# A decoder layer's mixer stage: another order of its steps, row loads in halves, and one of five value splits moved to GpSimd

### What does this kernel compute?

```python
def ssd(xh, dt, a, bm, cm, h0):                      # q = 128 tokens per chunk, 8 chunks
    ...
    cum = jnp.cumsum(dtc * a.reshape(g, r), axis=2)
    seg = cum[:, :, :, None] - cum[:, :, None, :]
    decay = jnp.exp(jnp.where(causal, seg, -jnp.inf))
    cb = jnp.einsum('bcign,bcjgn->bcijg', cc, bc)
    y_diag = jnp.einsum('bcijgr,bcjgrp->bcigrp', cb[..., None] * decay * dtc[:, :, None], xc)
    to_end = jnp.exp(cum[:, :, -1:] - cum) * dtc
    states = jnp.einsum('bcjgn,bcjgr,bcjgrp->bcgrpn', bc, to_end, xc)
    ...                                              # h_prev: state carried from chunk to chunk
    y_off = jnp.einsum('bcign,bcigr,bcgrpn->bcigrp', cc, jnp.exp(cum), h_prev)
    return (y_diag + y_off).reshape(b, s, nh, hp), h_last.reshape(b, nh, hp, D_STATE)

def dilated_branch_sample(q, k_all, v_all, rel_bias, window, dil):   # 3 branches, then merged
    ...
    logits = jnp.einsum('bthd,btjhd->bthj', q, kg, preferred_element_type=jnp.float32) * ATTN_SCALE
    logits = jnp.where(valid[None, :, None, :], logits + bias[None, None], -jnp.inf)
    m = jnp.max(logits, axis=-1, keepdims=True)
    pr = jnp.exp(logits - m)
    den = jnp.sum(pr, axis=-1)
    o = jnp.einsum('bthj,btjhd->bthd', pr, vg.astype(jnp.float32)) / den[..., None]
    return o, m[..., 0] + jnp.log(den)
```

### Which lines change?

- Rows of cumulative sums are loaded in two halves (8 heads each) with a semaphore for each; the first half of chunk n + 2 is issued ahead of the keys, once the first half of the inner products of chunk n is done.
- TensorE turns the first half of the next x before the first product with the values, the second after the second product (in the first iteration: as before, and after the new values).
- ScalarE casts tile 0, then does the first exponential and the first segment, then casts tiles 1 and 2, then the second segment (it was: three casts, exponential, two segments).
- VectorE weighs the first half of the next x ahead of the split of tile 3, and the second between the splits of tiles 3 and 4.
- From n = 1 on GpSimd makes the split of tile 2 (`split_v` in its program, counted by a semaphore of its own), between `new_bias` and `place`; VectorE's is left out. `splits` gives the counts that TensorE waits for.

```diff
@@ -1532,7 +1532,7 @@
         cb = misc_ps[:, 2 * P:4 * P].rearrange("p (g t) -> p g t", g=2)
         mixed = Mixed()
 
-        loaded, rows_loaded = kit.sems("ssd_loaded", 2), kit.sems("ssd_rows", 2)
+        loaded, rows_loaded = kit.sems("ssd_loaded", 2), kit.sems("ssd_rows", 4)
         z_loaded = kit.sems("ssd_zloaded")
         (zeroed, x_turned, bcb_made, x_kept, xdt_made, xw_made, btok_kept, cb_masked,
          seg_low, seg_exp, mix_made, in_made, grown_exp, grown_made, y_skipped,
@@ -1545,6 +1545,7 @@
         k_loaded, v_loaded = kit.sems("sa_kloaded", KB), kit.sems("sa_vloaded", VT)
         common, new_loaded, q_loaded, placed, new_biased = (kit.sems(f"sa_{n}") for n in (
             "common", "newloaded", "qloaded", "placed", "newbias"))
+        v_split_pool = kit.sems("sa_vsplitpool")
         (k_used, biased, exped, inverted, spread, p_flipped, p_kept, p_split, v_cast, v_split, v_used, owned,
          gathered, o_kept) = (
             kit.sems(f"sa_{n}") for n in (
@@ -1568,6 +1569,12 @@
 
         def half(g):
             return slice(g * 512, (g + 1) * 512)
+
+        def splits(b, t):
+
+            if b == 0:
+                return t + 1 if t < VS else t + 2
+            return VT + 1 + (VT - 1) * (b - 1) + t + (t < 2)
 
         def norm_ps(n):
             return off_ps if n + 1 < NC else misc_ps
@@ -1590,12 +1597,13 @@
                 sp.dma_start(zT[:], dram["z"][:, n * P:(n + 1) * P].rearrange("(f p) t -> p f t", p=P)
                              ).then_inc(z_loaded, 16)
 
-            def load_rows(n):
+            def load_rows(n, g):
+                hs = slice(8 * g, 8 * g + 8)
                 if n >= 2:
-                    sp.wait_ge(in_made, 2 * (n - 1))
-                sp.dma_start(mixm[n % 2][:].rearrange("p h t -> p (h t)"),
-                             dram["cum_rows"][n * NH:(n + 1) * NH, :].rearrange("h t -> (h t)").partition_broadcast(P)
-                             ).then_inc(rows_loaded[n % 2], 16)
+                    sp.wait_ge(in_made, 2 * (n - 2) + g + 1)
+                sp.dma_start(mixm[n % 2][:, hs, :].rearrange("p h t -> p (h t)"),
+                             dram["cum_rows"][n * NH + 8 * g:n * NH + 8 * g + 8, :].rearrange("h t -> (h t)").partition_broadcast(P)
+                             ).then_inc(rows_loaded[2 * (n % 2) + g], 16)
 
             def load_k(b):
                 for u in range(KB):
@@ -1625,14 +1633,16 @@
             sp.wait_ge(woven.biased, NT * NH)
             sp.wait_ge(woven.flipped, TICKS * NH)
             sp.wait_ge(woven.feat_stored, woven.xbc_stores)
-            load_rows(0)
+            load_rows(0, 0)
+            load_rows(0, 1)
             load_chunk(0)
             sp.wait_ge(woven.multiplied, TICKS * NH)
             load_v(0)
             woven.store_last(sp)
             for i in range(3):
                 sp.dma_start(own[i * NS:(i + 1) * NS, :], dram["v"][SEQ:NTOK, :]).then_inc(new_loaded, 16)
-            load_rows(1)
+            load_rows(1, 0)
+            load_rows(1, 1)
             sp.wait_ge(woven.ring.made, woven.dense)
             load_chunk(1)
             sp.wait_ge(woven.feat_stored, woven.stores)
@@ -1641,13 +1651,15 @@
             for j in range(2):
                 sp.wait_ge(woven.mix_stored[j], 16 * NPAIR)
             for n in range(NC):
+                if n + 2 < NC:
+                    load_rows(n + 2, 0)
                 if n + 1 < NC:
                     load_k(n + 1)
                 if n:
                     load_z(n)
                 if n + 2 < NC:
                     load_chunk(n + 2)
-                    load_rows(n + 2)
+                    load_rows(n + 2, 1)
                 if n + 1 < NC:
                     load_v(n + 1)
                 if n == NC - 2:
@@ -1689,7 +1701,10 @@
                     pe.wait_ge(p_kept, 2 * b + 2)
                     pe.wait_ge(p_split, 2 * b + 2)
                 pe.wait_ge(v_cast, u + 1 if u < VS else u + 2)
-                pe.wait_ge(v_split, u + 1 if u < VS else u + 2)
+                if t == 2 and b:
+                    pe.wait_ge(v_split_pool, b)
+                else:
+                    pe.wait_ge(v_split, splits(b, t))
 
                 def stacked(c):
                     return pe.matmul(s_ps[:, c:c + 512], p_turned[:, t, :], v_hi[:, u % VS, c:c + 512],
@@ -1815,6 +1830,8 @@
                         chunk_start(n + 1)
                     sample_turn(n)
                     states(n, 1)
+                    if n + 1 < NC:
+                        turn_x(n + 1, 0)
                 else:
                     states(n, 0)
                     inner(n, 0)
@@ -1825,17 +1842,17 @@
                     chunk_start(n + 1)
                 sample_values(n, 1)
                 if n + 1 < NC:
-                    turn_x(n + 1, 0)
+                    turn_x(n + 1, 1 if n else 0)
                 sample_values(n, 2)
                 if n == 0:
                     pe.wait_ge(zeroed, 5)
                     pe.wait_ge(v_cast, VS + 1)
                     pe.wait_ge(v_split, VS + 1)
                 sample_new_values(n)
-                if n + 1 < NC:
-                    turn_x(n + 1, 1)
                 if n:
                     norm_sums(n - 1)
+                else:
+                    turn_x(1, 1)
                 sample_values(n, 3)
                 sample_values(n, 4)
             mixed.pe_tail = sample_gather, turn_out, norm_sums
@@ -1881,6 +1898,12 @@
                 pool.tensor_tensor(grown[g][:], grown[g][:],
                                    xbc[n % 2][:, KD + 2 + g, :].unsqueeze(1).broadcast_to([P, NH // 2, P]),
                                    ALU.mult).then_inc(grown_made, 1)
+
+            def split_v(b, t):
+                u = VT * b + t
+                pool.wait_ge(v_cast, u + 2)
+                pool.tensor_tensor(v_lo[:, t, :], v[:, t, :], v_hi[:, u % VS, :].bitcast(F32),
+                                   ALU.subtract).then_inc(v_split_pool, 1)
 
             def decay(n, g):
                 pool.wait_ge(in_made, 2 * n + g + 1)
@@ -1913,6 +1936,7 @@
                 if n:
                     decay(n, 0)
                     new_bias(n)
+                    split_v(n, 2)
                 if n + 1 < NC:
                     place(n + 1)
                 if n:
@@ -1923,7 +1947,8 @@
                     weigh_x(n + 1)
                     grow(n + 1, 1)
                 if n == 1:
-                    pool.wait_ge(rows_loaded[0], 32)
+                    for g in range(2):
+                        pool.wait_ge(rows_loaded[g], 32)
                     kit.clear(pool)
             mixed.sum_squares = sum_squares
 
@@ -1931,8 +1956,8 @@
         def _(act):
             def segment(n, q):
                 m = mixm[n % 2]
-                if q == 0:
-                    act.wait_ge(rows_loaded[n % 2], 16 * (n // 2 + 1))
+                if q % 2 == 0:
+                    act.wait_ge(rows_loaded[2 * (n % 2) + q // 2], 16 * (n // 2 + 1))
                 for h in range(4 * q, 4 * q + 4):
                     act.activation(m[:, h, :], m[:, h, :], ACT.Relu, bias=cum[:, n, h:h + 1],
                                    scale=-1.0).then_inc(seg_low, 1)
@@ -1941,7 +1966,7 @@
                                scale=-1.0).then_inc(seg_exp, 1)
 
             def grow_exp(n, g):
-                act.wait_ge(rows_loaded[n % 2], 16 * (n // 2 + 1))
+                act.wait_ge(rows_loaded[2 * (n % 2) + g], 16 * (n // 2 + 1))
                 if n >= 2:
                     act.wait_ge(in_made, 2 * n + g - 1)
                 act.activation(grown[g][:], mixm[n % 2][:, 8 * g:8 * g + 8, :], ACT.Exp).then_inc(grown_exp, 1)
@@ -2003,16 +2028,24 @@
                 act.wait_ge(woven.mix_stored[j], 16 * NPAIR)
             keep_probs(0)
             for n in range(NC):
-                for t in range(VS):
-                    cast_v(n, t)
-                if n == 0:
+                cast_v(n, 0)
+                if n:
+                    if n + 1 < NC:
+                        grow_exp(n + 1, 0)
+                        segment_next(n + 1, 0)
+                    cast_v(n, 1)
+                    cast_v(n, 2)
+                    if n + 1 < NC:
+                        segment_next(n + 1, 1)
+                else:
+                    cast_v(0, 1)
+                    cast_v(0, 2)
                     act.wait_ge(new_loaded, 48)
                     act.wait_ge(woven.feat_stored, woven.stores)
                     act.activation(new_stack[0:3 * NS, :], own[0:3 * NS, :], ACT.Copy).then_inc(v_cast, 1)
-                if n + 1 < NC:
-                    grow_exp(n + 1, 0)
-                    segment_next(n + 1, 0)
-                    segment_next(n + 1, 1)
+                    grow_exp(1, 0)
+                    segment_next(1, 0)
+                    segment_next(1, 1)
                 if n:
                     exponent(n)
                     square(n - 1)
@@ -2152,7 +2185,6 @@
                     add_state(n, 0)
```

(8 more changed lines are left out.)

### What did one profiled run look like?

How to read it: one execution, slowest core, us unless ns; L and a number is a source line. 1 busy time by engine, 2 the same in 40 slices (tenths; PEclk the granted TensorE clock), 3 DMA queues, 4 the chain that set the end, 5 groups by cost and what they waited for, 6 DMA issues and landing times.

```text
span 1875.8 us, 33881 instructions
## 1 busy us (share of the span) xinstructions
PE 1798.2 (96%) x12872; PEld 1668.2 (89%) x12872; DVE 1406.7 (75%) x1933; ACT 916.0 (49%) x1694; POOL 1083.5 (58%) x876
## 2 busy tenths in 40 slices
PE   8999999999999999989979999899999999999999
PEld 7999999888888899855557899899999999999999
DVE  5788850699888777589987555897777779778776
ACT  5344422577777788578851023343333344444442
POOL 4588740577767666346552124355555568787774
PEclk9999999999999999989999999999999999999999
DMA  4444442745554443599975543224334376443432
GB/s 177 147 149 189 171 158 65 156 123 116 132 131 105 128 134 102 192 366 348 357 229 209 182 149 130 88 86 190 127 146 154 143 267 240 144 158 130 149 138 94
DMA packets 139100, 309.34 MB, mean 165 GB/s; under 512 B 31659, under 2 KB 65323, under 8 KB 135228
## 3 DMA queue, kind: packets, MB, share of 16 engines
q1 hardware_dynamic: 115356, 271.15, 43.4%
q10 hardware_dynamic: 23584, 36.04, 5.7%
HBM read 222.42 MB, written 93.28 MB: 168 GB/s over the span
## 4 chain that ended last, share of the span: by engine, by line
PE 73%; DVE 10%; issue 5%; DMA 5%; ACT 4%; POOL 2%; SPq 1%; ACTq 0%; DVEq 0%; POOLq 0%
PE ff_ps L2727 31%; PE proj_ps L469 9%; PE dense_ps L1055 7%; PE wo_psa L2565 5%; PE proj_ps L552 3%; PE att_t_ps L1087 2%; PE wo_psb L2694 2%; DVE silu_half L1216 2%; PE wo_psa L2694 1%; PE att_s_ps L1073 1%; PE att_s_ps L1074 1%; DVE att_p L1169 1%; PE att_pv_ps L1104 1%; PE att_pv_ps L1102 1%; DMA sa_v<-in_cache_v 1%
## 5 line engine op out<-in xcount | busy, mean ns | idle before, releaser
L2727 PE MATMUL ff_ps<-ff_set,ff_wring 128*128 128x264 f32 x5376 | 661.4, 286 | 9.0 <-DVE ff_set L3337 3.2
L2727 PEld LDWEIGHTS ff_ps<-ff_set,ff_wring 128*128 128x128 f32 x5376 | 659.0, 189 | 11.0 <-DVE ff_set L3337 3.6
L2399 POOL TENSOR_TENSOR ff_wring<-const,ff_wring 128x256 fp32r<-128x256 f32 (+1 forms) x192 | 213.7, 1117 | 146.6 <-ACT ff_wring L2892 146.0
L985 POOL TENSOR_SCALAR att_p<-att_p,att_rden 128x128 f32<-128x128 f32 (+6 forms) x112 | 196.9, 1767 | 117.3 <-DVE att_rden L1147 116.9
L2892 ACT ACTIVATE ff_wring<-const 128x256 fp32r<-128x256 f32 (+1 forms) x192 | 93.6, 489 | 221.8 <-PE ff_ps L2727 112.8
L3359 DVE TENSOR_TENSOR h<-h,ff_ps 128x528 f32<-128x528 f32 x192 | 133.1, 700 | 49.6 <-PE ff_ps L2727 46.1
L1282 ACT ACTIVATE att_pThi<-att_t_ps 128x512 fp32r<-128x512 f32 x192 | 93.3, 487 | 93.3 <-PE att_t_ps L1087 79.7
L1055 PE MATMUL dense_ps<-u_hi,w_hi 128*128 128x352 f32 x480 | 121.9, 335 | 4.7 <-POOL w_lo L254 2.2
L1169 DVE CUSTOM_DVE_ANT_0 att_p<-att_s_ps,att_bias 128x128 f32<-128x128 f32 (+7 forms) x128 | 94.8, 753 | 38.1 <-PE att_s_ps L1074 34.9
L1055 PE MATMUL dense_ps<-u_hi,w_lo 128*128 128x352 f32 x480 | 119.4, 330 | 0.0
L1156 DVE TENSOR_TENSOR att_pTlo<-att_t_ps,att_pThi 128x512 fp32r<-128x512 f32 x192 | 104.3, 550 | 20.0 <-ACT att_pThi L1282 19.4
(11 more groups left out here) (384 smaller groups left out, 4332.7 us busy)
## 6 DMA issues: line engine op xcount, KB each, us to landing
tmp_r_sets<-h SPq DMA_DIRECT2D x16, 1848.0 KB, 6.3
ff_setraw<-tmp_r_sets SPq DMA_DIRECT2D x56, 528.0 KB, 5.4
sa_k<-in_cache_k SPq DMA_DIRECT2D x32, 640.0 KB, 6.3
sa_v<-in_cache_v SPq DMA_DIRECT2D x40, 512.0 KB, 6.3
w_raw<-in_w_feat SPq DMA_DIRECT2D x36, 512.0 KB, 6.3
out_qk<-proj_out SPq DMA_DIRECT2D x16, 528.0 KB, 8.0
tmp_bias_rows<-tmp_table ACTq DMA_DIRECT2D x8, 1024.0 KB
att_bias<-tmp_bias_rows SPq DMA_DIRECT2D x16, 512.0 KB, 3.5
```

The source lines that it names most:

```text
L985: pool.tensor_scalar(slot(h, qt), slot(h, qt), rden[:, qt, :], None, ALU.mult).then_inc(normed, 1)
L2399: pool.tensor_tensor(w_set(n)[:, 1], operand(q, m), w_set(n)[:, 0].bitcast(F32), ALU.subtract).then_inc(fw_split, 1)
L2727: mm = pe.matmul(ff_ps[:, (b + g) * 512:(b + g) * 512 + HG], ws[:, wi, k, :], xs[:, xi, k, g * HG:(g + 1) * HG], start=(opens and k == 0 a ...
```

### How fast was the old version?

| | us |
|---|---|
| median of 3 runs | 1880.09 (1878.38 to 1880.43) |
| the profiled execution, its own time | 1877.65 |
| span of the profiled execution | 1875.8 |
| PE busy in the span | 1798.2 (96%) |
| DVE busy | 1406.7 (75%) |
| ACT busy | 916.0 (49%) |
| POOL busy | 1083.5 (58%) |

### Faster or slower?

The edit cost 0.89% of the run time.

The changed kernel takes 1896.4 us (median of 4 runs, 1891.65 to 1897.81) against 1879.24 us for the kernel before on the same chip: a ratio of 1.0089, with a 95% interval of 1.0074 to 1.0105. It is 17 us slower.

The account below looks back on a forecast made before the run. Transfers at 359 GB/s, share 1.02, were taken to bound full-transfer iterations. Five such iterations gain 3 us, the one loading less 2, the last 1.2: 6.2 us off 1880.1 gives 1874 us, between 1868 and 1880.

Parts of the forecast that it names:

- GpSimd's free time: In the stage from about 800 to 975 us, GpSimd is busy 12.9 of 21.4 us, so tile 2's split fits there.
- a product of 1.91 us: GpSimd's tensor product of the same size, taken as the measure for the split moved from VectorE, 1.20 us there.
- a chain: Cast, split, weighting, turn: the change frees from it TensorE's 1.38 us gap before the second turn of x.
- strongest way to the other side: Later casts delay GpSimd's split and state decay: 0.8 us lost in each of seven iterations, 1886 us; slower had chance 0.07.
- TensorE's two idle places: Idle 2.1 us per iteration: 0.74 us behind the probabilities' split, 1.38 us behind VectorE's weighting; closing them allows some 19.5 us.
- the sum: Gains over the stage: 3 us from five full-transfer iterations, 2 from the one loading less, 1.2 from the last; 6.2 us.
- The dip of the transfers: Near 868 us the queue waits for key buffers, about 0.6 us; the first half of the rows should fill it.
- the room in the transfers: At 359 GB/s and share 1.02 the only slack seen is about 0.6 us per full-transfer iteration, 3 us over five.
- The iteration that loads less: The iteration with transfer share 0.82 gains up to its 2.1 us of TensorE idle, taken as 2 us.

### Why was the prediction wrong?

The prediction was 1874 us, within 1868 to 1880 us, some 6 us less than before; the changed kernel took 1896.4 us, 17 us more.

**The main cause: GpSimd's split blocks VectorE's gate multiply.** The prediction gave the split of value tile 2 to GpSimd because GpSimd is busy for only 12.9 of 21.4 us in an iteration. That step failed. It counted GpSimd's free time and left out what VectorE does in that very moment, which is the gate multiply (the output of the scan times z). Both operations read two fp32 operands of 128x1024 from SBUF. When GpSimd started first, the gate took 3.39 us in place of 1.21 us, in seven of its eight executions; it ended 1.09 us after GpSimd, so it was held up entirely and not merely slowed. With nothing changed but a wait that puts GpSimd's split behind the gate, the gate took 1.22 us, an iteration fell from 24.12 to 21.08 us, and the kernel's ratio to the kernel before from 1.0089 to 1.0013, some 14 of the 17 us. The split itself was sized too short as well: 2.36 to 2.39 us on GpSimd, where the prediction went by a product of 1.91 us.

The Trainium skill, "SBUF — State Buffer", section "Who interferes with whom", says that a VectorE instruction with two SBUF inputs contends with a GpSimd instruction that reads SBUF, and that whichever issues first has the shared ports for the whole instruction while the other fully blocks. The traces agree in both directions: the gate that came second took 2.17 us longer, and where it came 0.25 us ahead of GpSimd's split, once in the old order, it kept its 1.22 us and GpSimd's split took 3.20 us. Where a split of VectorE came 0.16 us ahead of another product of GpSimd, it was again GpSimd's that took 2.82 in place of 1.91 us. VectorE's first step on the scores, with one input in PSUM, took 0.86 us beside GpSimd's split, as long as alone.

**The block alone is not 17 us.** With the split moved to GpSimd and everything else as before, the gate was blocked in the same way (3.38 us, six of eight executions) and the kernel was only 0.28% slower. With the new order and the split left on VectorE it was 0.12% slower, and the interval reaches down to nothing. Together they cost 0.89%. So taking the new order back and leaving the block, which is the kernel with the split moved alone, gives back some 11 of the 17 us, where putting the split behind the gate gives back 14: the block costs most where the order has already made VectorE late. Both delay the same step: in iterations 3 to 6 the gate ends 5.7 us after the first scores in the kernel before, 6.65 us with the new order alone, 7.5 to 7.9 us with the split alone, and 9.2 to 9.4 us with both. The two delays added up would make 8.5 to 8.8 us. VectorE's wait for the cast of tile 1 is longer too with both (1.46 to 1.96 us against 1.08 us with the new order alone), which is about what is missing.

**The sign of it was in the profile before, and was misread.** The prediction took the 2.30 us of one of VectorE's splits as its length and hoped to take it off a chain. Three of the other splits of the iteration took 1.20 to 1.21 us each. The long one started at 880.29 us. This is what GpSimd did then, in the kernel before:

```profile
879.10 2.41 POOL L1881 TENSOR_TENSOR ssd_grown<-ssd_grown,ssd_xbc 128x1024 f32<-128x1024 f32 x1
```

That product, for the carried state, ended at 881.51, and VectorE's split at 882.59, 1.08 us after it: the same block, before any change. Read so, it would have priced the move.

**What the delay set off.** The gate stands on the path: score steps, exponential, turn of the probabilities, products with the values. In the changed kernel TensorE was idle for 3.54 us before that turn. Behind this its granted clock was 0.50 to 0.78 for about 3.4 us, and it was busy for 20.58 us of an iteration against 19.6 us for the same instructions at full clock. The gate's 2.17 us and this 1.0 us make 3.2 us; putting the split behind the gate shortened the iteration by 3.04 us. The prediction had no term for the clock. The Trainium skill, "TensorE: Matmul & The Clock Gate", section "HAM oscillation — how this bites in real kernels", describes such a fall after each gap in a loop; this trace shows one in each of the iterations 1 to 6.

**The second failed step: the interleaved casts.** The prediction named, as its strongest way to the other side, that the exponential and a segment ahead of the casts of tiles 1 and 2 delay them, and left it out of its sum. The delay was real, but the prediction had it act through GpSimd's state decay, at 0.8 us in each iteration and 1886 us in all. It acts through VectorE: its split of tile 1 waited 1.08 us for the cast (with the split of tile 2 on VectorE, or behind the gate), and with it the gate and the scores behind. With the new order but VectorE's own split the kernel was no faster than before (1.0012, interval 0.9999 to 1.0026). With the casts first again and GpSimd's split behind the gate, it took 1875.34 us against 1880.38 us for the kernel before beside it, and iterations of 20.2 to 20.7 us.

**What held.** TensorE's two idle places in an iteration, 0.74 us before the first product with the values and 1.38 us before the second turn of x, were worth closing: with both faults mended (the split behind the gate, the casts first) both waits are gone from the trace and the kernel gains 5 us, where the sum said 6.2. Which part of the new order gives how much of that was not tried. The dip of the transfers that the first half of the rows was to fill is gone (a share of 0.95 or more just after the new scores start, 0.54 before). **What was sized too low** is the room in the transfers: five iterations were to gain 0.6 us each, because the share stood at 1.02. In the mended kernel four iterations with full transfers (2 to 5) took 20.2 to 20.7 us where they took 21.5, 0.8 to 1.2 us each, at 369 to 377 in place of 342 to 365 GB/s. The iteration that loads less was to gain 2 us and gained 1.2 us.

What stays open: in the mended kernel the stretch from the first scores of iteration 1 to those of iteration 7 is 8.1 us shorter and the whole only 5. Of the 8.1 us, 2.9 are iteration 1, whose clock was 1.00 there and 0.86 before, with a wait of TensorE before the turn of the probabilities of 1.40 in place of 2.92 us. The iteration ahead of it, which the order of ScalarE does not touch, is 1.5 us longer than before (33.67 against 32.22 us), and the output projection behind the stage gives back some 3 us; no run here takes these apart. One block is also left in the mended kernel: VectorE's split of tile 3 still takes 1.95 us, ends 1.09 us after a product of GpSimd, and TensorE waits 0.57 us for it.

### What carries over to other kernels?

Before work is moved to GpSimd to relieve VectorE, look in the timeline at what VectorE runs in the slot where it will land. If that has two SBUF inputs, expect what happened here, one engine standing still until the other's instruction is over; so let the slot be one in which VectorE reads PSUM, and hold it there with a wait. A duration that differs from its siblings of the same shape (2.30 beside 1.20 us) can be a wait that the profile counts as busy; look for another engine whose operation ends about one normal duration before it does. And when a step is put ahead of another on an in-order engine to fill its time, ask who waits for the step that was pushed back: here VectorE waited 1.08 us on the path, and iterations 2 to 6 were 0.4 to 1.2 us longer than with the casts first. Two delays on one path are to be tried together too: here they cost 0.12% and 0.28% alone and 0.89% together.

### What did the runs show of the hardware that was not expected?

- VectorE and GpSimd blocked one another completely on fp32 operations with all inputs in SBUF, and the one that came first was not slowed: 1.22 us for the gate with GpSimd's split behind it (3.20 us), 1.22 us for VectorE's split with GpSimd's product behind it (2.82 us), 2.39 us for GpSimd's split with the gate behind it (3.39 us). VectorE's busy time counts the blocked time, so VectorE had one operation less and was still busy for 19.7 of 24.1 us.
- In iterations 3 to 6 of the changed kernel an idle stretch of TensorE of 3.30 to 3.55 us was followed by about 3.4 us under full clock (0.50 for most of it); iterations 1 and 2, with 5.82 and 3.22 us idle, had about 7 us of it. With the split on GpSimd in the old order the four iterations with 1.92 to 1.97 us idle before the turn of the probabilities had about 3.4 us under full clock too, and the two with 1.30 and 1.64 us ran at 1.00. In the kernels with an unblocked gate iterations 2 to 6 ran at 1.00, with at most 1.30 us idle there.
- With all transfers of an iteration on one queue, 342 to 365 GB/s at a share of 1.00 to 1.03 (iterations 2 to 5 before) was not their limit: 369 to 377 GB/s were reached in shorter iterations, at a share of 1.05 to 1.06.
